# 8 KB of unread padding behind each 64 KB of a streamed weight array

### What is the reference?

```python
h = rmsnorm(x, norm_mix_g)
B, C, h_c, q, k, v = split(h @ w_in)
x = x + concat(rmsnorm(conv_mixer(B, C, h_c)), rmsnorm(attention(q, k, v))) @ w_out
qry = (rmsnorm(x, norm_ffn_g) @ w_query).reshape(256, 8, 256)
s1, s2 = qry[..., :128] @ sub_keys1.T, qry[..., 128:] @ sub_keys2.T
eidx, top_s = top 16 of all sums of the top 16 of s1 and the top 16 of s2
act = gelu(dot(expert_down[eidx], rmsnorm(x, norm_ffn_g)))
x = x + sum(softmax(top_s) * act * expert_up[eidx])
out = rmsnorm(x, final_norm_g)
```

### What was edited?

Each pair of units is stored as 16 blocks of 9 rows of 8 KB instead of 8. The ninth row is padding and is not read. The pair `SINGLES` is now kept like the others, and each of its two DMAs reads the left or the right 4 KB of every 8 KB row. What lands in SBUF is the same; the array in memory grows from 24 MB to 27 MB.

```diff
+BLOCK = 8
...
-            eng.dma_start(ring[:, at:at + 2, :].rearrange("p a d -> p (a d)"), stream[n // 2]
+            eng.dma_start(ring[:, at:at + 2, :].rearrange("p a d -> p (a d)"), stream[n // 2][:, 0:BLOCK, :]
                           ).then_inc(loaded[n // 2 % HOMES], 16)
...
                 for i in range(2):
                     sp.dma_start(ring[:, (SINGLES + i) % RING, :],
-                                 stream[SINGLES // 2].rearrange("(u a) (b d) -> u (a b) d", u=2, b=2)[i]
+                                 stream[SINGLES // 2][:, 0:BLOCK, i * D:(i + 1) * D]
                                  ).then_inc(single_loaded[i], 16)
...
-    singles = stream[SINGLES:SINGLES + 2].reshape(P, 2 * D)
-    stream = np.ascontiguousarray(stream.reshape(UNITS // 2, 2, P, D).transpose(0, 2, 1, 3)).reshape(UNITS // 2, P, 2 * D)
-    stream[SINGLES // 2] = singles
+    stream = stream.reshape(UNITS // 2, 2, P, D).transpose(0, 2, 1, 3).reshape(UNITS // 2, P // BLOCK, BLOCK, 2 * D)
+    stream = np.ascontiguousarray(np.pad(stream, ((0, 0), (0, 0), (0, 1), (0, 0))))
```

### What did one profiled run look like?

How to read it: one execution, slowest core, us unless ns; L and a number is a source line. 1 busy time by engine, 2 the same in 40 slices (tenths; PEclk the granted TensorE clock), 3 DMA queues, 4 the chain that set the end, 5 groups by cost and what they waited for, 6 DMA issues and landing times.

```text
span 193.1 us, 2157 instructions; the slowest of 8 cores (190.4 to 193.1 us)
## 1 busy us (share of the span) xinstructions
PE 100.0 (52%) x844; PEld 52.9 (27%) x844; DVE 88.3 (46%) x215; ACT 39.4 (20%) x72; POOL 48.3 (25%) x43
## 2 busy tenths in 40 slices
PE   0049989999997655344227001674034430443852
PEld 0037977874443322112003000121001110111521
DVE  1027797200126500983340889884443535343451
ACT  0154927213232311041005012100000000000031
POOL 1000270400000000287330003533534434347000
PEclk9999999999999999975555555555555555555885
DMA  5999999999999999999999999999999999999940
GB/s 143 260 299 341 322 339 346 329 328 365 326 338 350 339 345 343 322 374 322 317 321 338 334 345 321 329 348 339 343 355 336 346 345 334 343 341 331 268 168 27
DMA packets 9090, 61.11 MB, mean 317 GB/s; under 512 B 1012, under 2 KB 1140, under 8 KB 2168
## 3 DMA queue, kind: packets, MB, share of 16 engines
q0 software_dynamic: 4896, 33.56, 51.2%
q1 hardware_dynamic: 3320, 21.12, 32.7%
q10 hardware_dynamic: 864, 6.31, 10.1%
HBM read 60.85 MB, written 0.13 MB: 316 GB/s over the span
## 4 chain that ended last, share of the span: by engine, by line
DMA 63%; PE 18%; POOL 7%; issue 5%; ACT 3%; DVE 2%; POOLq 1%; another core or an unknown queue 1%; ACTq 0%; DVEq 0%
DMA ring<-in_experts,expert 37%; DMA ring<-in_stream 20%; DMA ring<-in_experts,late_rows 5%; POOL ring L335 5%; PE psum L702 4%; PE psum L783 2%; PE psum L763 2%; PE psum L764 2%; PE psum L765 2%; POOL lo L272 1%; POOL ring L345 1%; ACT hi L370 1%; POOLq L76 1%; ACT squares_keys L379 1%; DVE ring L653 1%
## 5 line engine op out<-in xcount | busy, mean ns | idle before, releaser
L702 PE MATMUL psum<-ring,spread 128*32 128x256 f32 x256 | 30.2, 617 | 59.9 <-DVE spread L660 57.7
L335 POOL DMA_INDIRECT ring<-in_experts,expert x30 | 35.6, 1187 | 96.8 <-PE psum L702 55.7
L653 DVE SCALAR_TENSOR_TENSOR ring<-ring,x_wide 128x1024 f32<-128x1024 f32 x32 | 39.0, 1227 | 36.6 <-DMA ring<-in_experts,expert 35.2
L702 PEld LDWEIGHTS psum<-ring,spread 128*32 128x32 f32 x256 | 9.2, 153 | 79.8 <-DVE spread L660 73.2
L450 ACT ACTIVATE gelu<-dots,stats 128x2 f32<-128x2 f32 (+1 forms) x17 | 5.0, 295 | 79.6 <-DVE ring L653 79.6
L702 PE MATMUL psum<-ring,ffn_T 128*32 128x256 f32 x128 | 10.1, 432 | 11.5 <-DMA ring<-in_stream 11.0
L272 POOL TENSOR_TENSOR lo<-ring,hi 128x1024 fp32r<-128x1024 f32 x3 | 7.2, 2398 | 29.8 <-ACT hi L370 29.8
L717 PE MATMUL psum<-h_T,ring 128*128 128x256 f32 x16 | 5.5, 516 | 12.4 <-DVE h_T L495 12.4
L370 ACT ACTIVATE hi<-ring 128x1024 fp32r<-128x1024 f32 x7 | 7.3, 1053 | 4.4 <-DMA ring<-in_stream 2.5
L522 DVE TENSOR_REDUCE stats<-psum 128x2 f32<-128x512 f32 x1 | 0.7, 692 | 16.2 <-PE psum L804 16.2
L702 PEld LDWEIGHTS psum<-ring,ffn_T 128*32 128x32 f32 x128 | 3.5, 117 | 17.0 <-DMA ring<-in_stream 14.7
(11 more groups left out here) (163 smaller groups left out, 148.3 us busy)
## 6 DMA issues: line engine op xcount, KB each, us to landing
ring<-in_stream SPq DMA_DIRECT2D x18, 1024.0 KB, 21.3
ring<-in_stream ACTq DMA_DIRECT2D x5, 1024.0 KB, 32.0
x_cols<-in_all_T ACTq DMA_DIRECT2D x1, 1038.0 KB, 11.1
squares_keys<-in_keys SPq DMA_DIRECT2D x2, 512.0 KB, 14.1
ring<-in_stream SPq DMA_DIRECT2D x2, 512.0 KB, 19.9
ring<-in_experts,expert POOLq DMA_INDIRECT x30, 11.8
out_x<-x_att SPq DMA_DIRECT2D x1, 128.0 KB, 1.7
ring<-in_experts,late_rows POOLq DMA_INDIRECT x4, 11.4
```

The lines of the kernel that those rows point to most:

```text
L335: pool.indirect_dma_start(ring[:, 2 * home(g):2 * home(g) + 2, :].rearrange("p a d -> p (a d)"), None, experts, bass.IndirectOffsetOnAxis( ...
L653: dve.scalar_tensor_tensor(down_of(g), down_of(g), 1.0, x_wide[:, :, :].rearrange("p c n -> p (c n)"), ALU.mult, ALU.mult, accum_out=dots[ ...
L702: done = pe.matmul(target[c * OWN:(c + 1) * OWN, :], left, rows[:, c * QUARTER:(c + 1) * QUARTER], start=start, stop=stop)
```

### How fast was the old version?

| quantity | value |
|---|---|
| device time, median of 3 runs | 195.47 us (194.74 to 195.57) |
| profiled execution, slowest core: span | 193.1 us |
| spans of the eight cores | 190.4 to 193.1 us |
| moved by DMA in the span | 61.11 MB, mean 317 GB/s |
| share of the span in the chain that ended last: DMA | 63% |
| of it, gathers from `in_experts` with `expert` | 37% |
| of it, loads from `in_stream` | 20% |
| busy: TensorE, VectorE, GpSimd, ScalarE | 52%, 46%, 25%, 20% |
| issue to landing of a pair: by SyncE, by ScalarE (median) | 21.3 us, 32.0 us |

### Did it help?

Run time went up by 18.5%.

The changed kernel takes 231.0 us (median of six runs, 230.46 to 231.99), the kernel before 195.06 us beside it (194.25 to 195.57). The ratio is 1.1846, with a 95% interval of 1.1813 to 1.1879. The change costs 35.9 us. Medians here take in all runs, while ratios leave out those in which the cores of one die ran longer at a lower clock than the others.

A forecast was written before the change was run, and what follows sets the result against it. The 16 DMA engines were taken to bound the kernel. At most 1.6 us at the start plus 0.4 us in the steady stream made 2.0 us (193.5); crediting a quarter, 0.5 us, gave 195.0 us, range 193.6 to 196.2.

The forecast's parts named there:

- the 16 DMA engines bound the kernel: Whole kernel: DMA share 0.98 to 1.00 in all four windows, so the bytes and the rate set the end.
- the change can act only on the rate of the stream's packets: Stream loads: the change removes no byte and no transfer, so only how fast stream packets run can move.
- the distance costs the steady stream next to nothing: Steady stream, 60 to 80 us: 341 GB/s against 343 for scattered gathers, so 0.4 us at most over 65 us.
- a quarter of a possible 1.6 us at the start: 5 to 15 us: 257 and 316 GB/s against 341 lose 1.6 us; the distance is given only a quarter.
- 0.1 us more for the steady stream: Steady stream, some 65 us: its at most 0.4 us, counted in the 2.0 us of which a quarter was credited.
- a less even cut among the engines: Steady stream: padded source cuts transfers less evenly; 335 instead of 341 GB/s costs 1.2 us, 196.6; slower by over 0.5%: 0.13.
- two engines read 64 KB apart before: Stream loads before the change: a 64 KB distance, where engines and cores starting in step could collide.

### Why was the prediction wrong?

**The main cause.** The loads of the stream became slow because the source now has 16 blocks as its outermost count, where it had 128 rows. The padding and the distance of 72 KB have no part in it. With 16 blocks and no padding the kernel took 230.16 us (a single run), with 32 blocks of 4 rows and the same amount of padding 195.34 us, and with 32 blocks that lie 72 KB apart 195.82 us. From 20 to 80 us the slowest core moved 223 to 228 GB/s with 16 blocks and 335 with 32; before it was 339.

**How the count acts.** This is shown in part. A kernel with the old source that wrote 64 partitions at a time had the same rate (222 GB/s) and the same median packet of 8 KB (595 ns, the changed kernel 596 ns, before 309 ns), and took 235.0 us; with as many transfers that wrote all partitions it took 203.1 us (each a single run). So transfers that reach half of the partitions have just this slowness. That the place of writing does the same in the changed kernel is argued: the trace doesn't say which engine wrote which partition, and no kernel was run whose 16 blocks go to partitions without a shared port.

The argument takes its geometry from two pages. By the Trainium skill, page DMA: Bandwidth & Descriptors, section The descriptor swizzle, a transfer to 128 partitions gives each engine two groups of four partitions, 32 apart, that belong to one port of SBUF, and each engine has a port of its own. By the Trainium skill, same page, section Why a DMA increments its semaphore by 16 and not by 1, the number of engines is the largest up to 16 that divides the slowest dimension (of a size above 1) of both sides. That gives 16 engines for 16 blocks and for 32, so the number alone doesn't tell the slow kernel from the fast one; the share of an engine must. My assumption is that with 16 blocks each engine takes one block, and so 8 neighbouring partitions. By the port table of the Trainium skill, page SBUF — State Buffer, section Door 1: The DMA port swizzle, partitions 0 to 3 and 32 to 35 have one port. Engines 0 and 4 would then write to the same one, and 16 engines in step to 8 ports of 16. Half of the ports at the page's 27.2 GB/s is an estimate of 218 GB/s; the eight cores of the changed kernel moved 222 to 228 GB/s from 20 to 80 us. The measured rate is 2 to 5% above the estimate, and no run here shows why.

**Point by point.**

- I said that the 16 DMA engines bound the kernel and that the change can act only on the rate of the stream's packets. The first half held: same packets, same bytes, 39.0 us more of engine time on the two queues that carry the stream, and a span that is 35.5 us longer. The second was too narrow, as two loads of keys that the change did not touch slowed beside the stream, from 159 to 269 and 275 ns for a packet of 4 KB.
- I said that the distance costs the steady stream next to nothing, since it ran at 341 GB/s and the scattered gathers at 343. That held: with 32 blocks 72 KB apart, or with 1 KB behind every row, the slowest core moved 335 and 337 GB/s from 20 to 80 us, and 339 before.
- I put a quarter of a possible 1.6 us at the start down to the distance, with 0.1 us more for the steady stream. That failed. With 1 KB behind every row the eight cores moved 266 and 306 GB/s on average from 5 to 10 and from 10 to 15 us, with 32 blocks 72 KB apart 276 and 296, and before 268 and 310. The first of these kernels took 195.2 us, so the distance was worth nothing. Something else slows the first 15 us, and none of the runs shows what.
- The step that failed most is the size of the risk. I named a less even cut among the engines as the strongest way to a slower kernel, and gave it 6 GB/s, 335 in place of 341, and 1.2 us. It was 116 GB/s over the window of 20 to 80 us (339 to 223), and 35.9 us. The 6 GB/s stood on no row, and even the 196.6 us that they gave lay above my range, which ended at 196.2. I took the cut as a matter of how evenly bytes are shared. An uneven one would leave some engines without packets, and their mean busy share was 1.02 in that window. What happened in its place is that nearly every packet took twice as long; by the argument above, because of which partitions are written at the same time.
- I also took over that two engines read 64 KB apart before. Nothing in the rows showed it, and no run does. The difference between 16 and 32 blocks speaks against it, without proof: the old speed comes back where an engine can take rows in groups of four.

### What carries over to other kernels?

Look at the dimensions of a transfer, not only at its bytes and addresses: an outermost count of 16 on the memory side of a load to 128 partitions made this kernel 18% slower, while 32 blocks of 4 rows, or 128 rows at a distance of 8 or 9 KB, did not. Other counts were not tried. Padding behind every row cost nothing here (195.2 us) and kept the short issue (0.33 us, not 0.54), but no padding brought a gain either. Loads to 64 partitions, one after the other, ran at the same low rate (222 GB/s), and a DMA share of 1 says nothing about it: read the GB/s beside it, and compare the time of a packet.

### What did the runs show of the hardware?

- An outermost count of 16 in place of 128 or 32, with packets, bytes and destination unchanged, doubles the time of nearly every packet: a median of 596 ns for 8 KB in place of 309. The rate falls by less, from 339 to 223 GB/s, as the mean was 395 ns before and is 584 now.
- The slow stretch has no long tail: 95% of its packets take at most 644 ns, while the fast kernel has a median of 309 and a 95% mark of 779 ns.
- Unchanged transfers on the same engines are slowed while the slow stream runs. Two loads of keys, 128 rows of 4 KB, had a median packet of 269 and 275 ns in place of 159, and the gathers that met the end of the stream 460 ns in place of 309.
- With a source of three dimensions the first packet of the stream started at 5.8 us on core 0, and with two dimensions at 1.75 us. With 32 blocks this did not show in the time of the kernel (195.34 us).
- Two transfers of 4 KB per row in place of one of 8 KB took the kernel from 195.1 to 203.1 us in a single run, in which four of the eight cores were slower than the others by 3.6 to 6.4 us. The median packet of 4 KB took 159 ns, which is what the same size took before.
